# A hybrid encoder block with gathered experts: one gather of u and v per expert in place of two

## The chip, the cores and the metric

The kernel runs on one core of a Trainium2 chip. The metric is the device time of one execution in microseconds (us). The core has five engines with their own lists of instructions: TensorE (PE in the profile, its weight loads PEld), VectorE (DVE), ScalarE (ACT), GpSimd (POOL) and SyncE (SP), and 16 DMA engines that they share. Before the change three runs took 1909.45, 1913.01 and 1919.91 us; their median is 1913.01.

## The reference

512 tokens of width 1024 go through attention and a gated delta rule, a projection with a residual, a norm, and then the PEER mixer, with which the change deals. It scores each token against 2 x 128 keys in each of 8 heads, picks the 16 best of 128 x 128 experts, and adds up their v rows, each weighted by the gelu of the token's product with the expert's u row:

```python
s_top, i_top = lax.top_k(scores, PEER_TOPK)
...
f_s, f_i = lax.top_k(cand.reshape(T, PEER_HEADS, PEER_TOPK * PEER_TOPK), PEER_TOPK)
experts = jnp.take_along_axis(cand_idx.reshape(T, PEER_HEADS, PEER_TOPK * PEER_TOPK), f_i, axis=-1)
gates = jax.nn.softmax(f_s, axis=-1)
...
uc = u_tab[ec]
hid = jax.nn.gelu(jnp.einsum('td,ted->te', xc, uc).astype(F32), approximate=False)
vc = v_tab[ec]
return jnp.einsum('te,ted->td', (gc * hid).astype(vc.dtype), vc)
```

So each of 128 tokens of a tile needs 8 x 16 = 128 u rows and 128 v rows of 1024 floats (4 KB) each. A last norm follows.

## The kernel before, in words

Up to about 500 us the kernel works on attention and the delta rule, which the change leaves alone. Then the 512 tokens are four tiles of 128. Tiles 0 and 3 are *gathered*: for each token the 16 experts of a head are read by index. Tiles 1 and 2 are *dense*: all 16384 experts are multiplied with them on TensorE, in 64 pairs of 128-key rows, and the chosen ones are kept by a matrix of gates (GA on chip for one tile, spilled to HBM and read back in parts, GB, for the other).

The gathered part is written as groups g of 16 positions s. A group is one head of one gathered tile, so there are 16 groups with rows; row r = 16 g + s has 128 tokens' rows, 128 x 4 KB = 0.5 MB for u and as much for v. In position (g, s):

- GpSimd issues the u gather of row r (L1114) and, one group later, the v gather of row r - 16 (L1120), by turns in one list. There are four u buffers and four v buffers. A u buffer is free after its dot, a v buffer after it was added.
- VectorE makes the dot of u row r with the tokens (`dot`, L1450). Once a group it searches the experts of the next group (`top_experts`, L1329 to L1376, at s = 4, after the dot and before the addition), and makes the group's 16 weights (`weights`, L1463) at s = 1 of the next group, after ScalarE's gelu of all 16 dots.
- A v row is added a group later: in groups 1 to 3 by TensorE (`v_sum`, L1657), with a diagonal matrix of the weights that ScalarE makes (`diag`); after that by VectorE (`acc`, L1479) in position s + 2. The first XH = 3 groups of v rows go to TensorE, and the loop has a 17th block of positions, with v rows and no dots.

Beside this, in group 1 VectorE picks the experts of the dense tiles (`pick`, `decode`, L1402 to L1412; `pick_gates`, L1420, waits for an exponential of ScalarE), while TensorE makes the queries (`query`, L1616; 128x256 moving for a tile pair "ab", 128x128 for "c" and "d") and scores (L1629), which ScalarE copies out; in groups 2 and 3 VectorE spreads the gates (`spread_i`, L1440 and L1443), TensorE turns them into tiles (`g_tile`, L1649) and ScalarE stores them. Four of the dense pairs' hidden products (`hid`, L1669) are made there ahead, in one piece each.

From position 64 the *sweep* runs: TensorE takes `hid(n + 4)` and `gather_v(n)` (L1682) in turn for 64 pairs; ScalarE makes the gelu, VectorE multiplies with the gates (`pair`, L1493 and L1495) at fixed positions, one pair every 3.25 positions. The pairs' keys come through SyncE's queue, 1 MB for u and 1 MB for v each, in two buffers. All orders are written out by hand; no scheduler moves anything.

## Time and profile before

The profiled execution took 1911.03 us; its span is 1909.1 us.

| what | value |
|---|---|
| TensorE matmul busy | 1708.2 us, 89% |
| VectorE busy | 1200.0 us, 63% |
| ScalarE busy | 328.0 us, 17% |
| GpSimd busy | 729.2 us, 38% |
| gathers, POOL's DMA queue | 268.48 MB, 38.0% of 16 engines' span |
| loads and stores, SP's DMA queue | 182.98 MB, 24.8% |
| u rows on the chain that ended last | 24% of the span |

The page cuts the span into 40 equal slices of 47.7 us. Tenths of busy time (9 is 90% or more), and what the DMA engines moved:

```profile
PE   6999799988978985786989999899999899899997
DVE  4633443543478885877875676666666766766665
DMA  8000000005064342476789999998999999999997
GB/s 319 1 1 1 1 1 1 1 1 195 29 233 166 106 133 96 145 282 270 238 321 399 363 375 371 344 385 340 362 402 376 365 382 362 365 383 370 384 359 257
```

A digit is a mean over a slice and does not say who waits for whom; for that there are the waits (engine, line, what it waited for, us in total, times, longest) and the timeline (start, length, engine, line, operation, output and input, count, and in brackets the idle time before it and its releaser).

### The profile page before, as it was taken

The numbers are of one execution on the slowest core, as the hardware profiler recorded it, in microseconds if no ns is written. First come the engines' busy times: TensorE is split into PE (matmuls) and PEld (weight loads), VectorE is DVE, ScalarE is ACT, GpSimd is POOL, SyncE is SP. The second block draws the span as 40 slices with busy tenths as digits, with TensorE's granted clock in tenths as the row PEclk, the third lists the DMA queues.
The fourth block names the chain that finished last, engine by engine and source line by source line (L and its number), as shares of the span: only waits on it lengthen the run. The fifth ranks groups of instructions, "written<-read, shape, count | busy, mean of one in ns | idle before, by whom it ended". The sixth has DMA issues, their size and how long they took to land.

```text
span 1909.1 us, 20176 instructions
## 1 busy us (share of the span) xinstructions
PE 1708.2 (89%) x7114; PEld 1151.9 (60%) x7114; DVE 1200.0 (63%) x2712; ACT 328.0 (17%) x572; POOL 729.2 (38%) x656
## 2 busy tenths in 40 slices
PE   6999799988978985786989999899999899899997
PEld 3455578778555774564656665565666566566663
DVE  4633443543478885877875676666666766766665
ACT  3213123222121111432520010000100100100001
POOL 0001644633051121343644445335454454454443
PEclk9999799999989998898999999999999899999999
DMA  8000000005064342476789999998999999999997
GB/s 319 1 1 1 1 1 1 1 1 195 29 233 166 106 133 96 145 282 270 238 321 399 363 375 371 344 385 340 362 402 376 365 382 362 365 383 370 384 359 257
DMA packets 117412, 452.74 MB, mean 237 GB/s; under 512 B 11456, under 2 KB 16832, under 8 KB 108608
## 3 DMA queue, kind: packets, MB, share of 16 engines
q0 software_dynamic: 73856, 268.48, 38.0%
q1 hardware_dynamic: 43456, 182.98, 24.8%
q8 instruction: 57, 0.93, 0.2%
q14 instruction: 43, 0.35, 0.1%
HBM read 440.92 MB, written 10.49 MB: 236 GB/s over the span
## 4 chain that ended last, share of the span: by engine, by line
PE 36%; DMA 25%; DVE 18%; issue 11%; POOL 8%; ACT 2%; DVEq 1%; POOLq 0%; SPq 0%; ACTq 0%
DMA R<-in_peer_u,SMALL 24%; POOL R L1120 5%; PE PS L1616 5%; PE PS L760 4%; DVE H L1479 3%; PE PS L907 3%; PE PS L1657 3%; PE PS L1669 3%; PE PS L1682 2%; PE PS L915 2%; DVE R L1450 2%; PE PS L919 2%; PE PS L788 1%; DVE R L1440 1%; PE PS L1649 1%
## 5 line engine op out<-in xcount | busy, mean ns | idle before, releaser
L1120 POOL DMA_INDIRECT R<-in_peer_v,SMALL x256 | 308.7, 1206 | 672.3 <-DVE H L1479 396.9
L1682 PE MATMUL PS<-R,R1B 128*128 128x512 f32 x1024 | 467.1, 611 | 52.7 <-DVE R1B L1495 48.0
L1669 PE MATMUL PS<-MIXT,R 128*128 128x256 f32 x2048 | 452.9, 379 | 2.4 <-ACT MIXT L1127 2.4
L1669 PEld LDWEIGHTS PS<-MIXT,R 128*128 128x128 f32 x2048 | 389.1, 190 | 81.2 <-issue 31.5
L1682 PEld LDWEIGHTS PS<-R,R1B 128*128 128x128 f32 x1024 | 199.0, 196 | 287.8 <-issue 279.0
L1114 POOL DMA_INDIRECT R<-in_peer_u,SMALL x256 | 276.9, 1082 | 174.5 <-issue 75.3
L1479 DVE SCALAR_TENSOR_TENSOR H<-R,SMALL,H 128x1024 f32<-128x1024 f32 x208 | 267.0, 1284 | 17.9 <-DMA R<-in_peer_v,SMALL 15.3
L1450 DVE CUSTOM_DVE_ANT_1 R<-R,MIXT 128x1024 f32<-128x1024 f32 x128 | 156.7, 1225 | 187.6 <-DMA R<-in_peer_u,SMALL 187.1
L1450 DVE CUSTOM_DVE_ANT_0 R<-R,R1B 128x1024 f32<-128x1024 f32 x128 | 156.4, 1225 | 118.2 <-DMA R<-in_peer_u,SMALL 116.5
L1649 PE MATMUL PS<-R 128*128 128x128 f32 x512 | 77.8, 306 | 48.0 <-DVE R L1443 47.9
L1657 PE MATMUL PS<-R,MIXT 128*128 128x512 f32 x192 | 98.3, 637 | 23.6 <-ACT MIXT L1127 19.4
L1649 PEld LDWEIGHTS PS<-R 128*128 128x128 f32 x512 | 70.3, 213 | 71.4 <-DVE R L1443 66.3
L1127 ACT ACTIVATE SMALL<-SMALL 128x16 f32<-128x16 f32 (+3 forms) x41 | 8.7, 215 | 574.0 <-DVE SMALL L1450 332.5
L356 POOL TENSOR_TENSOR R1B<-R1B,CONST 128x512 f32<-128x512 f32 x56 | 73.5, 1330 | 67.4 <-PE PS L907 53.3
L1127 ACT ACTIVATE R1A<-PS 128x512 f32<-128x512 f32 x64 | 66.6, 1065 | 116.0 <-PE PS L1649 116.0
L1127 ACT ACTIVATE MIXT<-PS 128x512 f32<-128x512 f32 (+1 forms) x66 | 39.0, 605 | 242.8 <-DVE R1B L1495 236.2
L1657 PEld LDWEIGHTS PS<-R,MIXT 128*128 128x128 f32 x192 | 35.2, 203 | 54.3 <-ACT MIXT L1127 28.4
L760 PE MATMUL PS<-MIXT,R1A 128*128 128x512 f32 x144 | 63.9, 593 | 2.1 <-DVE MIXT L508 2.1
L365 ACT ACTIVATE R1B<-PS 128x512 f32<-128x512 f32 x62 | 37.0, 597 | 160.6 <-PE PS L907 106.8
L301 POOL TENSOR_TENSOR R1A<-R,SMALL 128x128 f32<-128x128 f32 x4 | 2.0, 514 | 163.1 <-PE PS L788 163.0
L708 DVE TENSOR_TENSOR R1B<-R1B,PS 128x256 f32<-128x256 f32 x40 | 16.9, 421 | 70.3 <-PE PS L919 70.3
L1616 PE MATMUL PS<-R1B,R1A 128*128 128x128 f32 x512 | 59.9, 275 | 1.1 <-ACT R1B L1127 1.1
(268 smaller groups left out, 2028.4 us busy)
## 6 DMA issues: line engine op xcount, KB each, us to landing
R<-in_u_keys SPq DMA_DIRECT2D x64, 1024.0 KB, 8.0
R<-in_peer_v SPq DMA_DIRECT2D x64, 1024.0 KB, 8.8
R1A<-in_peer_wq SPq DMA_DIRECT2D x2, 4096.0 KB, 17.6
g_spill<-R1A SPq DMA_DIRECT2D x2, 4096.0 KB, 15.7
CONST<-g_spill SPq DMA_DIRECT2D x16, 512.0 KB, 11.2
R1A<-in_w_in SPq DMA_DIRECT2D x4, 1152.0 KB, 9.5
R1A<-in_w_out SPq DMA_DIRECT2D x2, 2048.0 KB, 10.1
R<-in_peer_u,SMALL POOLq DMA_INDIRECT x256, 7.9
```

Source lines behind the costliest of these rows:

```text
L356: nc.gpsimd.tensor_tensor(h4(LO[d]), h4(A[d][:, 0:512]), over_rows(cmat[f"off_{D_}{l}"], NH), ALU.mult).then_inc(sem("level" + D_), 1)
L760: ins = mm(PS[:, c % 2, :], w_in_at(k, c0, c0 + P), n1T[:, k, :], start=k == 0, stop=k == KD - 1)
L1114: pool.indirect_dma_start(UR[s % UN], None, peer_u[0], bass.IndirectOffsetOnAxis(ap=EXPERT[g % 3][:, s:s + 1], axis=0)) \
L1120: pool.indirect_dma_start(VR[s % VN], None, peer_v[0], bass.IndirectOffsetOnAxis(ap=EXPERT[(g - 1) % 3][:, s:s + 1], axis=0)) \
L1127: return nc.scalar.activation(out, in_, f, **kw).then_inc(sem(name), 1)
L1450: v.tensor_tensor_reduce(out=u, in0=u, in1=N2[tile_of(g)], scale=1.0, scalar=0.0, op0=ALU.mult, op1=ALU.add, accum_out=HID[g % 2][:, s:s + ...
L1479: v.scalar_tensor_tensor(out=H[:, t, :], in0=VR[s % VN], scalar=WGT[g % 2][:, s:s + 1], in1=H[:, t, :], op0=ALU.mult, op1=ALU.add).then_in ...
L1616: ins = mm(PS[:, 6 + n % 2, w_ * w:w_ * (w + 1)], WQ[j // NH][:, k, cols(2 * (j % NH) + w)], x2t[:, k, :], start=k == 0, stop=k == KD - 1)
L1649: ins = mm(PS[:, 2 + q % 2, cols(k)], OJ[q % 2][:, k, :], OI[q % 2][:, k, :], start=True, stop=True)
L1657: ins = mm(PS[:, c, :], DG[r % DN], VR[s % VN][:, 512 * c:512 * c + 512], start=r == 0, stop=r == TOPK * XH - 1)
L1669: ins = mm(PS[:, 4 + n % 4, 2 * P * i:2 * P * (i + 1)], u[:, i, k, :], N2TD[:, k, :], start=k == 0, stop=k == KD - 1)
L1682: ins = mm(PS[:, 2 * c + half, :], w[:, i, c, :], vd[:, i, 512 * half:512 * half + 512], start=False, stop=n == PAIRS - 1 and i == 1)
```

## The change

u and v of an expert stand next to each other in one table, `uv_rows`, laid out before the launch, 8 KB a row. One gather (1 MB) brings both. There are four buffers of 8 KB, freed when the v half has been added. The gate is normalised once a group ahead of its rows (`gate`). ScalarE makes each row's weight right after its dot (`row_weight`: gelu of one column, then a copy scaled by the gate). The row is added in the position after its dot: group 0 by VectorE, groups 1 to 3 by TensorE in the same position as the dot, the others by VectorE. So the block without dots is gone, there are 256 positions and not 272, and a pair of the sweep comes every 3 positions. The last four of TensorE's 20 queries of group 1 go into group 2, and the hidden products ahead of the sweep are cut into eight parts each. The norm of tile 0's result moves into the middle of group 8.

```diff
-UN, VN, DN = 4, 4, 8
+RN, DN = 4, 8
...
-XH = 3
+XH = 4
 AHEAD = 4
-HID_AT = [(2, 5), (2, 13), (3, 4), (3, 10)]
-SWEEP_FROM = (XH + 1) * TOPK
+HID_PARTS = 8
+HID_FROM, HID_TO = 2 * TOPK + 4, 4 * TOPK
+SWEEP_FROM = XH * TOPK
...
 QUERIES = [("c", 0), ("c", 1), ("ab", 0), ("ab", 1), ("c", 2), ("ab", 2), ("ab", 3), ("ab", 4), ("c", 3)] \
-    + [("ab", j) for j in range(5, PH)] + [("c", j) for j in range(4, PH)] + [("d", j) for j in range(PH)]
+    + [("ab", j) for j in range(5, PH)] + [("c", j) for j in range(4, PH)] \
+    + [("d", (j + NH) % PH) for j in range(PH)]
...
-        UR = [R2[:, D * j:D * (j + 1)] for j in range(UN)]
-        VR = [R2[:, D * (UN + j):D * (UN + j + 1)] for j in range(VN)]
+        ROW = [R2[:, 2 * D * j:2 * D * (j + 1)] for j in range(RN)]
+        UR, VR = [r[:, 0:D] for r in ROW], [r[:, D:2 * D] for r in ROW]
...
-            span = TOPK * (2 * PH + 1) - SWEEP_FROM
+            span = TOPK * 2 * PH - SWEEP_FROM
             return [n for n in range(PAIRS) if SWEEP_FROM + n * span // PAIRS == p]
+
+        def parts_at(p):
+
+            parts = AHEAD * HID_PARTS
+            return [n for n in range(parts) if HID_FROM + n * (HID_TO - HID_FROM) // parts == p]
...
+            def free(r):
+
+                if r < TOPK:
+                    hold("v_acc", r + 1)
+                elif r < TOPK * XH:
+                    hold("v_sum", r + 1 - TOPK)
                 else:
-                    hold("v_acc", row - TOPK * XH)
...
-            for g in range(2 * PH + 1):
-                if g < 2 * PH:
-                    hold("experts", g + 1)
+            for g in range(2 * PH):
+                hold("experts", g + 1)
                 for s in range(TOPK):
                     r = TOPK * g + s
-                    if g < 2 * PH:
-                        if r >= UN:
-                            hold("u_dot", r + 1 - UN)
-                        pool.indirect_dma_start(UR[s % UN], None, peer_u[0],
-                                                bass.IndirectOffsetOnAxis(ap=EXPERT[g % 3][:, s:s + 1], axis=0)) \
-                            .then_inc(sem(f"u_row{s % UN}"), 16)
-                    if g:
-                        if r - TOPK >= VN:
-                            v_free(r - TOPK + 1 - VN)
-                        pool.indirect_dma_start(VR[s % VN], None, peer_v[0],
-                                                bass.IndirectOffsetOnAxis(ap=EXPERT[(g - 1) % 3][:, s:s + 1], axis=0)) \
-                            .then_inc(sem(f"v_row{s % VN}"), 16)
+                    if r >= RN:
+                        free(r - RN)
+                    pool.indirect_dma_start(ROW[r % RN], None, uv_rows,
+                                            bass.IndirectOffsetOnAxis(ap=EXPERT[g % 3][:, s:s + 1], axis=0)) \
+                        .then_inc(sem(f"row{r % RN}"), 16)
...
-            def gelu(g):
-                act.wait_ge(sem("u_dot"), TOPK * (g + 1))
-                act_(GEL[g % 2], HID[g % 2], ACT.Gelu, "gelu")
+            def row_weight(g, s):
+
+                if s == 0:
+                    act.wait_ge(sem("gate"), g + 1)
+                act.wait_ge(sem("u_dot"), TOPK * g + s + 1)
+                nc.scalar.activation(GEL[g % 2][:, s:s + 1], HID[g % 2][:, s:s + 1], ACT.Gelu)
+                act.drain()
+                act_(WGT[g % 2][:, s:s + 1], GEL[g % 2][:, s:s + 1], ACT.Copy, "weight", scale=GATE[g % 2][:, s:s + 1])
...
-                    act.wait_ge(sem("weight"), g + 1)
+
+                r = TOPK * (g - 1) + s
                 if r >= DN:
                     act.wait_ge(sem("v_sum"), r + 1 - DN)
+                act.drain()
                 act_(DG[r % DN], ident, ACT.Copy, "diag", scale=WGT[g % 2][:, s:s + 1])
...
+            gates(1)
+            row_weight(0, 0)
+            row_weight(0, 1)
             rms(2)
             root(1)
             root(2)
+            row_weight(0, 2)
+            row_weight(0, 3)
             normed(1)
             normed(2)
+            for s in (4, 5, 6):
+                row_weight(0, s)
             queries(2)
+            row_weight(0, 7)
             scores(2)
+            for s in (8, 9, 10):
+                row_weight(0, s)
             queries(3)
+            row_weight(0, 11)
             scores(3)
-            gates(1)
-            gelu(0)
+            for s in range(12, TOPK):
+                row_weight(0, s)
             act.wait_ge(sem("out_mm"), T)
             rms(3)
...
+                    row_weight(g, s)
+                    if g < XH:
+                        diag(g, s)
                     if g == 1:
-                        if 1 <= s < 12:
+                        if s:
                             scores(3 + s)
-                        if s < 12:
...
+                        if s == 12:
+                            normed(3)
+                        queries(4 + s)
+                        if s == 14:
                             picked_gates(2)
                     if g == 2:
-                        if s == 0:
-                            scores(len(QUERIES) - 1)
+                        if s < 5:
+                            scores(19 + s)
+                        if s < 4:
+                            queries(20 + s)
...
-                    if s == 8 and g + 1 < 2 * PH:
+                    if s == 6 and g + 1 < 2 * PH:
                         gates(g + 1)
...
+                if g >= 2:
+                    dve.wait_ge(sem("weight"), TOPK * (g - 1))
                 v.tensor_scalar(GATE[par], BEST, BEST[:, 0:1], None, ALU.subtract).then_inc(sem("gate_arg"), 1)
...
+                v.tensor_scalar(GATE[par], GATE[par], gsum[par], None, ALU.mult).then_inc(sem("gate"), 1)
...
             def acc(g, s):
                 r, t = TOPK * g + s, tile_of(g)
-                dve.wait_ge(sem(f"v_row{s % VN}"), 16 * (r // VN + 1))
-                if r > TOPK * XH:
-                    dve.wait_ge(sem("v_acc"), r - TOPK * XH)
-                v.scalar_tensor_tensor(out=H[:, t, :], in0=VR[s % VN], scalar=WGT[g % 2][:, s:s + 1], in1=H[:, t, :],
+                done = r if g == 0 else r - TOPK * (XH - 1)
+                dve.wait_ge(sem("weight"), r + 1)
+                if done:
+                    dve.wait_ge(sem("v_acc"), done)
+                v.scalar_tensor_tensor(out=H[:, t, :], in0=VR[r % RN], scalar=WGT[g % 2][:, s:s + 1], in1=H[:, t, :],
                                        op0=ALU.mult, op1=ALU.add).then_inc(sem("v_acc"), 1)
...
-            for g in range(2 * PH + 1):
+            for g in range(2 * PH):
+                gate(g)
...
+                    dot(g, s)
+                    if (g, s) == (XH, 1):
+                        add_sums()
+                    if r and (r - 1 < TOPK or r - 1 >= TOPK * XH):
+                        acc((r - 1) // TOPK, (r - 1) % TOPK)
+                    if (g, s) == (0, 1):
+                        residual(2)
+                        rms(2)
+                    if (g, s) == (0, 3):
+                        normed(1)
+                        normed(2)
...
                         spread_i(2 * (TOPK * (g - 2) + s) + 1)
                     for n in pairs_at(TOPK * g + s):
                         pair(n)
-                if g > XH:
-                    acc(g - 1, 14)
-                    acc(g - 1, 15)
-                if g == PH + 1:
-                    dve.wait_ge(sem("finb_in"), 16)
-                    finish(0, H[:, 0, :], 0)
+                    if (g, s) == (PH, 10):
+                        dve.wait_ge(sem("finb_in"), 16)
+                        finish(0, H[:, 0, :], 0)
+            acc(2 * PH - 1, TOPK - 1)
...
             def v_sum(g, s):
-                r = TOPK * g + s
-                pe.wait_ge(sem("diag"), r + 1)
-                pe.wait_ge(sem(f"v_row{s % VN}"), 16 * (r // VN + 1))
+                r, k = TOPK * g + s, TOPK * (g - 1) + s
+                pe.wait_ge(sem("diag"), k + 1)
                 for c in range(2):
-                    ins = mm(PS[:, c, :], DG[r % DN], VR[s % VN][:, 512 * c:512 * c + 512],
-                             start=r == 0, stop=r == TOPK * XH - 1)
+                    ins = mm(PS[:, c, :], DG[k % DN], VR[r % RN][:, 512 * c:512 * c + 512],
+                             start=k == 0, stop=k == TOPK * (XH - 1) - 1)
...
-            def hid(n):
-
-                pe.wait_ge(*since(f"u_keys{n % 2}", 16 * (n // 2 + 1)))
-                if n >= 4:
...
+                steps = [(i, k) for i in range(2) for k in range(KD)]
+                if part is not None:
+                    steps = steps[2 * part:2 * part + 2]
+                for i, k in steps:
+                    ins = mm(PS[:, 4 + n % 4, 2 * P * i:2 * P * (i + 1)], u[:, i, k, :], N2TD[:, k, :],
+                             start=k == 0, stop=k == KD - 1)
```

VectorE's list at the end of the program, where R is the row buffers and H the result, before: the last two dots (the first ISA row of each is the dot, the next reads its sum) and the first part of what follows.

```order
L1450 ISA R,SMALL<-R,MIXT 128x1024 [waits u_row2]
L1450 ISA SMALL 128x1
L1479 SCALAR_TENSOR_TENSOR H<-R,SMALL,H 128x1024 [waits v_acc,v_row0]
L1450 ISA R,SMALL<-R,MIXT 128x1024 [waits u_row3]
L1450 ISA SMALL 128x1
L1479 SCALAR_TENSOR_TENSOR H<-R,SMALL,H 128x1024 [waits v_acc,v_row1]
L1493 TENSOR_TENSOR R1B<-MIXT,R1A 128x2x128 [waits conv_tp,silu]
L1495 TENSOR_TENSOR R1B<-MIXT,CONST 128x2x128 [waits w_qkv0_in]
L1479 SCALAR_TENSOR_TENSOR H<-R,SMALL,H 128x1024 [waits v_acc,v_row2]
L1479 SCALAR_TENSOR_TENSOR H<-R,SMALL,H 128x1024 [waits v_acc,v_row3]
L1458 RECIPROCAL R1B<-R1B 128x1 [waits gate_exps]
L1463 SCALAR_TENSOR_TENSOR SMALL<-SMALL,R1B 128x16 [waits gelu]
```

Now the same place, from the last dots to the closing norm:

```order
L1489 SCALAR_TENSOR_TENSOR H<-R,SMALL,H 128x1024 [waits v_acc,weight]
L1503 TENSOR_TENSOR R1B<-MIXT,R1A 128x2x128 [waits conv_tp,silu]
L1505 TENSOR_TENSOR R1B<-MIXT,CONST 128x2x128 [waits w_qkv1_in]
L1463 ISA R,SMALL<-R,MIXT 128x1024 [waits row2]
L1463 ISA SMALL 128x1
L1489 SCALAR_TENSOR_TENSOR H<-R,SMALL,H 128x1024 [waits v_acc,weight]
L1463 ISA R,SMALL<-R,MIXT 128x1024 [waits row3]
L1463 ISA SMALL 128x1
L1489 SCALAR_TENSOR_TENSOR H<-R,SMALL,H 128x1024 [waits v_acc,weight] x2
L1510 TENSOR_SCALAR R1B<-R1B 128x1 [waits y_act]
L1512 RECIPROCAL R1B<-R1B 128x1 [waits y_act]
```

Before, 16 additions and the weights of the whole group stand behind the last dot, with v rows of their own to wait for; now the last two additions stand directly behind it.

ScalarE's list in group 0, from the copies of the two transposed tiles (MIXT) over the copies of two queries (R1B, 128x512) and their scores to the gelu of the whole group:

```order
L1127 ACTIVATE MIXT<-PS 128x8x128 [waits n2t_mm] x2
L1127 ACTIVATE R1B<-PS 128x512 [waits score_mm,q_mm]
L1127 ACTIVATE R<-PS 128x256 [waits score_mm]
L1127 ACTIVATE R<-PS 128x256
L1127 ACTIVATE R1B<-PS 128x512 [waits score_mm,q_mm]
L1127 ACTIVATE R<-PS 128x256 [waits score_mm]
L1127 ACTIVATE R<-PS 128x256
L1127 ACT_TABLE_LOAD
L1127 ACTIVATE SMALL,R1B<-SMALL 128x16 [waits gate_arg]
L1127 ACT_TABLE_LOAD
L1127 ACTIVATE SMALL<-SMALL 128x16 [waits u_dot]
L1127 ACTIVATE MIXT,SMALL<-H 128x4x256 [waits h_sum,out_mm]
```

Now, from the fifth row weight on: L1175 is the gelu of one column, the L1128 row on 128x1 behind it the weight.

```order
L1175 ACTIVATE SMALL<-SMALL 128x1 [waits u_dot]
L1128 ACTIVATE SMALL<-SMALL 128x1
L1175 ACTIVATE SMALL<-SMALL 128x1 [waits u_dot]
L1128 ACTIVATE SMALL<-SMALL 128x1
L1175 ACTIVATE SMALL<-SMALL 128x1 [waits u_dot]
L1128 ACTIVATE SMALL<-SMALL 128x1
L1128 ACTIVATE R1B<-PS 128x512 [waits score_mm,q_mm]
L1175 ACTIVATE SMALL<-SMALL 128x1 [waits u_dot]
L1128 ACTIVATE SMALL<-SMALL 128x1
L1128 ACTIVATE R<-PS 128x256 [waits score_mm]
L1128 ACTIVATE R<-PS 128x256
L1175 ACTIVATE SMALL<-SMALL 128x1 [waits u_dot]
```

Each row weight now stands between the copies that TensorE's queries need, and one of them (row 7) stands behind a query's copy.

## Rows read from the trace of the kernel before

**Rows 1.** Stages: busy us (count) of each engine, granted clock, DMA share, GB/s

```profile
565.00:758.00 193.00, 156.44 (x870) 121.47 (x869) 148.52 (x531) 34.06 (x81) 37.37 (x37) 0.96 0.39 127
758.00:957.00 199.00, 159.72 (x760) 115.02 (x760) 159.91 (x461) 75.38 (x104) 89.91 (x62) 0.89 0.68 238
957.00:1855.00 898.00, 842.10 (x2862) 548.05 (x2863) 600.02 (x1096) 75.07 (x126) 417.97 (x380) 0.97 0.96 369
1855.00:1909.00 54.00, 41.59 (x104) 19.71 (x102) 30.95 (x38) 6.95 (x13) 18.49 (x15) 0.94 0.74 270
```

**Rows 2.** Waits of the sweep, 957 to 1855 us: total us, times, longest

```profile
DVE R L1450 <- DMA R<-in_peer_u,SMALL: 277.9, 130, 5.2
...
PE PS L1682 <- DVE R1B L1495: 48.0, 12, 7.5
```

**Rows 3.** Timeline of TensorE: a query, the first pair, the last pairs

```profile
582.79 3.73 PE L1616 MATMUL PS<-R1B,R1A 128*128 128x128 f32 x32
...
971.57 7.07 PE L1669 MATMUL PS<-MIXT,R 128*128 128x256 f32 x32
978.47 1.88 PE L1682 MATMUL PS<-R,R1B 128*128 128x512 f32 x4
...
1859.87 13.90 PE L1682 MATMUL PS<-R,R1B 128*128 128x512 f32 x32
...
1892.40 8.83 PE L1682 MATMUL PS<-R,R1B 128*128 128x512 f32 x16 [2.91 <-DMA R<-in_peer_v]
```

**Rows 4.** Timeline of GpSimd in the sweep, two gathers of one loop

```profile
1474.12 0.94 POOL L1120 DMA_INDIRECT R<-in_peer_v,SMALL  x1 [2.63 <-DVE H L1479]
1475.37 0.94 POOL L1114 DMA_INDIRECT R<-in_peer_u,SMALL  x1 [0.30 <-issue]
```

**Rows 5.** Landings: u rows in the sweep, in group 0; whole run, median last

```profile
DMA to landing us min/median/max: 5.2/8.5/14.7
...
DMA to landing us min/median/max: 4.3/5.3/5.9
...
R<-in_u_keys SPq DMA_DIRECT2D x64, 1024.0 KB, 8.0
...
R<-in_peer_v,SMALL POOLq DMA_INDIRECT x256, 7.0
```

**Rows 6.** Timeline of VectorE around the search for experts in group 11

```profile
1503.64 1.22 DVE L1450 CUSTOM_DVE_ANT_1 R<-R,MIXT 128x1024 f32<-128x1024 f32 x1 [1.90 <-DMA R<-in_peer_u,SMALL]
...
1513.90 1.28 DVE L1479 SCALAR_TENSOR_TENSOR H<-R,SMALL,H 128x1024 f32<-128x1024 f32 x1
...
1523.89 1.23 DVE L1450 CUSTOM_DVE_ANT_1 R<-R,MIXT 128x1024 f32<-128x1024 f32 x1 [3.31 <-DMA R<-in_peer_u,SMALL]
```

**Rows 7.** Timeline of VectorE at the end: last dot, a wait, last addition, norm

```profile
1852.15 1.23 DVE L1450 CUSTOM_DVE_ANT_1 R<-R,MIXT 128x1024 f32<-128x1024 f32 x1 [0.47 <-DMA R<-in_peer_u,SMALL]
...
1873.61 1.28 DVE L1479 SCALAR_TENSOR_TENSOR H<-R,SMALL,H 128x1024 f32<-128x1024 f32 x1 [3.85 <-DMA R<-in_peer_v,SMALL]
...
1895.20 1.28 DVE L1479 SCALAR_TENSOR_TENSOR H<-R,SMALL,H 128x1024 f32<-128x1024 f32 x1 [0.84 <-DMA R<-in_peer_v,SMALL]
1897.70 0.15 DVE L1500 TENSOR_SCALAR R1B<-R1B 128x1 f32<-128x1 f32 x1 [1.22 <-ACT R L1127]
```

**Rows 8.** Waits of group 1, 565 to 758 us

```profile
DVE R1B L1420 <- ACT SMALL L1127: 22.1, 1, 22.1
```

**Rows 9.** Waits of groups 2 and 3, 758 to 957 us

```profile
DVE R L1440 <- PE PS L1649: 22.7, 5, 6.6
```

**Rows 10.** Timeline of ScalarE in groups 0 and 1

```profile
558.65 0.60 ACT L1127 ACTIVATE R1B<-PS 128x512 f32<-128x512 f32 x1 [10.23 <-PE PS L1616]
...
571.22 0.21 ACT L1127 ACTIVATE SMALL<-SMALL 128x16 f32<-128x16 f32 x1
...
571.55 1.28 ACT L1127 ACT_TABLE_LOAD   x1
...
588.84 1.06 ACT L1127 ACTIVATE MIXT<-H 128x1024 f32<-128x1024 f32 x1 [15.78 <-DVE H L1307]
```

108 lines of the change are left out of this document (36 added, 72 removed).

## The prediction

> **What bounds the kernel now.** I read the page first, then the engines stage by stage, then the waits of the long last stage, then the timeline of one stretch of it. The profiled execution took 1911.03 us, of which 1909.1 are the span: 1.9 us lie around it. It is 2 us below the median of the three runs, 1913.01, so the sum is made against 1911.03 and the step to the median is within what is rounded. A change below about 0.5% (9.6 us) can't be told from none here.
>
> The stages are cut at the first dot of a group. [Rows 1] has group 1 (565 to 758 us), groups 2 and 3 (758 to 957), then the sweep, in which the 192 u rows of groups 4 to 15 go beside the dense pairs (957 to 1855), and a tail (1855 to 1909) in which only v rows and the last pairs are left. In the sweep TensorE is busy 842 of 898 us, but the DMA engines are busy at 0.96 of their time, at 369 GB/s, in the same window. VectorE is busy two thirds of it. Which of them leads is told by the waits [rows 2]: VectorE waits 277.9 us for u rows, in 130 pieces; TensorE waits 48.0 us for VectorE's weights (L1495); VectorE never waits for TensorE there. So the rows pace VectorE and VectorE paces TensorE, whose own pace is near: a pair is 6.9 us of L1669 (978.47 less 971.57) and 6.9 us of L1682 (half of 13.90) [rows 3], and 13.8 us for 3.25 positions are 4.24 us a position, against 898/192 = 4.68 measured.
>
> How the rows pace themselves is seen in one loop [rows 4]. POOL keeps one order: v gather, u gather, v gather. The v gather waits for the buffer that an accumulation (L1479) frees; the u gather behind it needs nothing but stands behind it. Accumulation ends, v gather (0.94) and u gather (0.94) with 0.30 between, the u row lands a median 8.5 us after its issue [rows 5], dot 1.2, accumulation 1.3: that is 1.25 + 8.5 + 2.6, some 12.4 us, and it is three positions long, so 4.1 us a position. Once a group the search for experts stops VectorE [rows 6]: the dot before it starts at 1503.64, the addition behind it at 1513.90, so the search takes 9.1 us, and the third dot after it waits 3.31 us for its row, whose gather stood behind the held v gather. From the group starts at 957 and 1855 over 12 groups a group takes 74.8 us.
>
> **The tail.** After the last dot (1852.15) the kernel has 16 more positions without dots. VectorE alternates accumulations of 1.28 us with waits of up to 3.85 us for v rows, and the last accumulation starts at 1895.20 [rows 7]. TensorE's last pair starts at 1892.40 [rows 3].
>
> **What the change removes.** (a) All of position block 16 goes: u and v arrive together, so the last accumulation follows the last dot. By [rows 7], from 1855 to 1897, this is some 42 us of wall, and with the finish of 12 us (1897 to 1909) left over the new tail should be about 12 us. The 64 pairs then have to fit into 192 positions, one each 3 positions, so TensorE needs 13.8/3 = 4.6 us a position, above the 4.24 of before and just under the 4.68 that the rows give now. (b) 256 of 512 gathers on POOL. POOL is not full (418 of 898 us), so what this buys is only the 1.25 us between the v gather's start and the u gather's in the loop, if latency rules the loop: 1.25/3 = 0.4 us a position. (c) L1420's wait of 22.1 us in group 1 [rows 8], in which VectorE stands until TensorE and ScalarE have gone through all 20 queries of that group: four of them now come in group 2, and the exponential that VectorE waits for is placed one position earlier. (d) the 6.9 us lumps of four hidden products in groups 2 and 3: VectorE's waits for L1649's tiles are 22.7 us [rows 9], and they go in large part.
>
> **What it adds, before the sweep.** Group 0's 16 accumulations now lie on VectorE: 16 x 1.28 = 20.5 us. Between dots come ScalarE's two small operations per row. No row shows that pair; the nearest is one ACTIVATE on 128x16 at 0.21 us [rows 10], so it is 0.4 us plus a drain, bounded by 0.4 and by 1.5 us a row (the small operation after a table load of 1.28). I take 0.7. In steady state it lies under the next dot (1.2 us) and costs nothing; in group 0 it is not covered, since ScalarE's list interleaves it with the two queries: the weight of row 7 comes after query 2, that of row 11 after query 3. Query 2 ended on TensorE at 558.6 [rows 10], query 3 some 9 us later; both move some 6 us later since the norms before them wait for three accumulations and two more table loads. So row 7's weight is ready at about 566, row 12's at about 576, and the rows after it come at the pace of their landing: group 1 starts near 590 and not at 565, 25 us later. Group 1's first v_sum on TensorE waits for ScalarE, which waits for the residual (L1307, ended at 588.8) that VectorE reaches in that group's fourth position: it moves from 592 to about 617. VectorE is the full engine there (148.5 of 193 us busy, and of the rest 22.1 is the stall of c), so its 25 us are lost, 22 come back, and I add 10 us for the new coupling: a row's buffer is now free only after TensorE's v_sum of the same position, and in group 1 the two engines wait for each other by turns. Group 2 starts about 13 us late. Groups 2 and 3: four queries more at 3.7 us each (14.8, L1616 at 582.79 [rows 3]), the hidden products in pieces beside a VectorE that is busy 160 of 199 us, less most of the 22.7 us of (d): 0, between -15 and +20. Before the sweep: **+13 us**, between -10 and +35.
>
> **The sweep.** Three paces are close. By bytes: 898 x 369 GB/s is 331.4 MB, the tail's 54 x 270 is 14.6; less the 16 v gathers of 0.52 MB that move ahead of the sweep, 8.4, 337.6 MB remain. At 369 GB/s they take 915 us, 4.77 us a position. By TensorE: 4.6 a position, 882 us, less the four hidden products made ahead (27.6): 854; at the window's mean clock of 0.97 880 us. By the loop: acc, gather 0.94, landing, dot, acc, again three positions, since a row is freed one position after its own dot and feeds the dot three later. The landing of 1 MB isn't in the trace. It is not under 5.2 us, the shortest u row of 0.5 MB, nor over 7.0 + 8.5 = 15.5, both halves in a row [rows 5]. The nearest is the pair v, u of now, from the issue of the first to the landing of the second: 1.25 + 8.5 = 9.75 us. I take 9.5: (9.5 + 0.2 + 2.5)/3 = 4.1 us a position. The search now stands behind the accumulation: 2.5, search 9.1, 2.5 and a landing are 24 us for four positions, so a group takes 12 x 4.1 + 24 = 73 us, 4.6 a position. What the u half costs by lying idle until the accumulation, the shared landing gives back. The largest of the three counts, and it is the bytes': **915 us** from 970 to 1885.
>
> The Trainium skill (DMA: Bandwidth & Descriptors, Anatomy of one DMA) gives a gather about 2.0 us plus its bytes at 436 GB/s. By it, as an estimate, 1 MB lands 1.2 us after 0.5 MB, not twice as late; the shortest landing of this trace (4.3 us for 0.5 MB, group 0, [rows 5]) is above its 3.2 us. With it the loop would stay shorter than the bytes' pace, as in the sum.
>
> The same page (Queues, rings and completion order) has each DMA engine take turns between queues by packets. A gather of larger packets would by that take more from the key loads. The key loads land in 8.0 us [rows 5], against three blocks of 6.9 between the release of their buffer and its next use, so they could give some; it would change who waits, not the bytes.
>
> Sum: 957 + 13 + 915 + 12 = 1897 span, 1899 with what lies around. The gathers' packets of 8 KB instead of 4 may run a little nearer to the engines' limit (some slices of the page, in the table above, show 385 to 402 GB/s at the same 9 in ten), so I set the sweep 4 us shorter: **1895 us**.
>
> **The rivals.**
> 1. *TensorE's pace*: the fabric is not the wall, only the loop was. For it: slices at 402 GB/s; 1.25 us less in the loop; packets twice as large. Against it: 0.96 busy. Sweep 880 at the clock of now from its first product (971.6 [rows 3], + 13), finish 10: 984.6 + 880 + 10 + 1.9 = 1877; at full clock 1851.
> 2. *The start eats the gain*: the coupling in groups 0 to 3 costs 30, not 13. For it: ScalarE now waits for VectorE's dot ahead of each query copy, so three engines go in lockstep. Then 957 + 30 + 911 + 12 + 1.9 = 1912: no difference.
> 3. *The held row* (slower): the buffer of 8 KB is kept from landing until the accumulation a position later. For it: four buffers, and each now waits for two uses. If 1 MB lands in 12.4 us, well inside my bounds, three positions take 15.1 us, the block with the search 26.7, a group 12 x 5.03 + 26.7 = 87 us and the sweep 1045: 957 + 13 + 1045 + 12 + 2 = 2029. In general a group takes 5L + 25 us; the sweep may take 927 us, 77.3 a group, before the gain is gone, so the point is a landing of 10.4 us. Against it: by the same count the loop then keeps 10.4 x 1.05/4.77 = 2.3 MB of rows on the way at once, where now it is (8.5 + 7.0) x 0.52/4.68 = 1.7 MB, so the engines would be as full as now. A landing that long is a sign that the bytes rule, not a cause.
> 4. *Not what it says*: a row of 8 KB is written as two descriptors and a gather takes POOL 1.9 us instead of 0.94. Then the loop has 1 us more, a group 78 us, the sweep 932: 957 + 13 + 932 + 12 + 2 = 1916.
>
> **How the numbers follow.** The forecast (1895) has 0.42, TensorE's pace 0.18, the start 0.20, the held row 0.15 (half of it near its threshold, 1920 to 1950), the descriptors 0.05. Faster: the first two, less 0.02 for the forecast's upper edge: 0.58. Same: that 0.02, 0.17 of the start and 0.04 of the descriptors: 0.23. Slower: 0.15 and the 0.03 and 0.01 left of those: 0.19. The range reaches down to rival 1 at full clock, 1851, and up to the slow cases' near end: 1851 to 1932. The likeliest case alone has 1880 to 1905.
>
> **What would show it.** In the new profile: last accumulation within 3 us of the last dot and the span ending some 12 us later; the first dot of group 4 near 970; 256 gathers at 0.94 to 1.2 us; the landing of a row between 8.5 and 10.4 us; GB/s of the sweep at 365 to 380; VectorE's waits on rows still the largest of the sweep, TensorE's on L1495's successor smaller than 48 us. Wrong would be: a sweep over 930 us, a wait of VectorE on TensorE's pairs, or group 4 starting after 990.

## The result, and the profile of the changed kernel

The change makes the kernel 3.3% faster: a median of 1852.92 us (1850.52 to 1853.4, 4 runs) against 1916.46 (1909.45 to 1921.76, 4 runs), a ratio of 0.967 with a 95% interval of 0.963 to 0.971. The forecast was 1895. The direction was right and the time lies at the low edge of the range (1851), but 42 us under the forecast: a gain of 18 us was forecast (on 1913.01, the median of three runs), and 64 was measured. The profiled execution took 1853.4 us with a span of 1851.6; before it was 1911.03 with 1909.1, so 57.5 us of span are to be accounted for.

The stages of the changed kernel, cut in the same way as [rows 1] (busy us and count of each engine in the order TensorE, its weight loads, VectorE, ScalarE, GpSimd; then granted clock, DMA share, GB/s):

```profile
588.00:758.00 170.00, 125.01 (x705) 101.42 (x703) 148.73 (x532) 38.00 (x98) 19.86 (x18) 0.89 0.39 141
758.00:957.00 199.00, 165.75 (x866) 123.36 (x867) 160.61 (x458) 98.15 (x177) 31.61 (x31) 0.91 0.61 232
957.00:1837.00 880.00, 866.92 (x2972) 564.95 (x2970) 599.44 (x1104) 164.31 (x499) 207.37 (x189) 0.99 0.96 383
1837.00:1851.00 14.00, 0.00 (x0) 0.00 (x0) 7.92 (x13) 5.54 (x12) 0.00 (x0) 0.55 0.28 113
```

Against [rows 1]: group 1 starts 22 us later and is 22 us shorter (by its first dots, 587.1 and 757.9, for 564.9 and 757.9); groups 2 and 3 take 199 us as before; the sweep starts where it did (957) and is 18 us shorter, with TensorE busy 867 of 880 us; the tail shrinks from 54 to 14 us. By the first and last dots themselves: start of group 4 +0.8 (956.8 to 957.6), 192 positions of dots 895.4 to 878.9 (-16.5), what comes after the last dot 57 to 15 (-42). That is the whole 57.5.

The largest waits of the sweep, 957 to 1837 us (who waited, for whom: total us, times, longest):

```profile
POOL R L1121 <- DVE H L1489: 641.6, 183, 11.2
DVE R L1463 <- DMA R<-in_uv_rows,SMALL: 247.8, 130, 9.4
...
DVE R1B L1503 <- ACT MIXT L1128: 18.7, 8, 3.6
...
PE PS L1692 <- DMA R<-in_peer_v: 7.7, 2, 5.4
```

TensorE's 48.0 us of waiting for VectorE's weights [rows 2] are gone, and in the pairs all that is left is 7.7 us for the last value keys. VectorE still waits some 248 us for rows, not much less than before, and the loop of the rows hardly waits for the pairs: 18.7 us in 8 pieces for what ScalarE makes of the hidden products (L1503), and for TensorE itself only GpSimd's 4.0 us on the last sum of group 3. So the rows no longer hold TensorE up, and TensorE does not hold the rows up either.

TensorE's timeline late in the sweep (start, duration, line):

```profile
1757.10 7.07 PE L1678 MATMUL PS<-MIXT,R 128*128 128x256 f32 x32
1764.00 7.03 PE L1692 MATMUL PS<-R,R1B 128*128 128x512 f32 x16
1770.87 7.07 PE L1678 MATMUL PS<-MIXT,R 128*128 128x256 f32 x32
1777.78 7.03 PE L1692 MATMUL PS<-R,R1B 128*128 128x512 f32 x16
```

The pairs follow each other every 13.77 us with no gap. The first hidden product of the sweep starts at 972.0 and the last pair ends at 1836.1: 864 us for 60 hidden and 64 output products, where 124 x 6.89 = 854 and the wait of 7.7 make 862. Before, the same 124 products ran from 971.6 to 1901.2, 930 us. TensorE is full.

The rows are full too. The last pair ends at 1836.1 and the last dot starts at 1836.6, and the chain that ended last, followed back from the last instruction, runs over the rows and not over TensorE's pairs (L1678, L1692), which are missing from it:

```profile
DMA R<-in_uv_rows,SMALL 31%; DVE H L1489 6%; PE PS L762 4%; PE PS L1663 4%; PE PS L1623 3%; PE PS L909 3%; PE PS L917 2%; PE PS L921 2%; PE PS L1656 2%; DVE R L1463 2%; PE PS L790 1%; PE PS L772 1%; PE PS L738 1%; PE PS L1595 1%; ACT R1A L1128 1%
```

TensorE's own pace is 13.77 us for three positions, 73.4 us for a group of 16; the groups took a mean of 74.0. The sweep of the changed kernel is thus a tie of two paths. In e6 below, whose sweep has the same orders, the chain of that stretch runs over TensorE's pairs instead (48.2% and 47.5% of it).

The end on VectorE (start, duration, line; in brackets the idle time before and what ended it), to be read beside [rows 7]:

```profile
1834.15 1.23 DVE L1463 CUSTOM_DVE_ANT_1 R<-R,MIXT 128x1024 f32<-128x1024 f32 x1 [9.42 <-DMA R<-in_uv_rows,SMALL]
1836.58 1.23 DVE L1463 CUSTOM_DVE_ANT_1 R<-R,MIXT 128x1024 f32<-128x1024 f32 x1
...
1839.49 1.28 DVE L1489 SCALAR_TENSOR_TENSOR H<-R,SMALL,H 128x1024 f32<-128x1024 f32 x1 [0.47 <-DVE H L1489]
1841.99 0.15 DVE L1510 TENSOR_SCALAR R1B<-R1B 128x1 f32<-128x1 f32 x1 [1.22 <-ACT R L1128]
```

The last addition starts 2.9 us after the last dot, where it was 43 us. Ahead of the dot before the last VectorE waits 9.42 us, as the gather for it, issued at 1819.2, takes 14.9 us, the longest of the sweep (landing view, 957 to 1840 us). That is not in every execution: in the repeat e12 no wait for a row in the sweep is longer than 6.2 us.

```profile
DMA to landing us min/median/max: 5.7/9.3/14.9
```

A row of 1 MB lands in a median of 9.3 us; half of it took 8.5 [rows 5].

### The profile page after: what moved, and what is told of

It reads as the page before. It is cut to its first block, busy times and chain, and to the rows that moved or that the text cites. A ratio compares the mean times of both kernels' runs of the same rounds, so it can differ in the third digit from the quotient of the medians.

```text
span 1851.6 us, 20420 instructions
## 1 busy us (share of the span) xinstructions
PE 1683.7 (91%) x7114; PEld 1146.5 (62%) x7114; DVE 1196.8 (65%) x2712; ACT 454.1 (25%) x1073; POOL 423.7 (23%) x400
## 4 chain that ended last, share of the span: by engine, by line
PE 31%; DMA 31%; DVE 21%; issue 9%; ACT 4%; POOL 2%; DVEq 1%; ACTq 0%; POOLq 0%; SPq 0%
DMA R<-in_uv_rows,SMALL 31%; DVE H L1489 6%; PE PS L762 4%; PE PS L1663 4%; PE PS L1623 3%; PE PS L909 3%; PE PS L917 2%; PE PS L921 2%; PE PS L1656 2%; DVE R L1463 2%; PE PS L790 1%; PE PS L772 1%; PE PS L738 1%; PE PS L1595 1%; ACT R1A L1128 1%
## 5 line engine op out<-in xcount | busy, mean ns | idle before, releaser
L1121 POOL DMA_INDIRECT R<-in_uv_rows,SMALL x256 | 280.2, 1095 | 1086.9 <-DVE H L1489 687.2
L1692 PE MATMUL PS<-R,R1B 128*128 128x512 f32 x1024 | 451.6, 594 | 7.7 <-DMA R<-in_peer_v 7.7
L1678 PE MATMUL PS<-MIXT,R 128*128 128x256 f32 x2048 | 456.5, 379 | 0.0
L1678 PEld LDWEIGHTS PS<-MIXT,R 128*128 128x128 f32 x2048 | 387.0, 190 | 77.2 <-issue 28.9
L1692 PEld LDWEIGHTS PS<-R,R1B 128*128 128x128 f32 x1024 | 195.1, 191 | 228.8 <-issue 216.4
L1175 ACT ACTIVATE SMALL<-SMALL 128x1 f32<-128x1 f32 x256 | 51.9, 203 | 750.3 <-DVE SMALL L1463 750.2
L1663 PE MATMUL PS<-R,MIXT 128*128 128x512 f32 x192 | 102.9, 663 | 41.6 <-ACT MIXT L1128 41.6
L1656 PEld LDWEIGHTS PS<-R 128*128 128x128 f32 x512 | 70.3, 201 | 51.6 <-DVE R L1456 34.0
L1656 PE MATMUL PS<-R 128*128 128x128 f32 x512 | 71.6, 285 | 31.5 <-DVE R L1456 31.5
L1128 ACT ACTIVATE SMALL<-SMALL 128x1 f32<-128x1 f32 (+2 forms) x281 | 80.7, 288 | 49.8 <-DVE SMALL L1304 24.7
L1128 ACT ACTIVATE R1A<-PS 128x512 f32<-128x512 f32 x64 | 67.8, 1060 | 89.5 <-PE PS L1656 89.5
L1623 PEld LDWEIGHTS PS<-R1B,R1A 128*128 128x128 f32 x512 | 60.2, 196 | 2.3 <-ACT R1B L1128 1.3
L1595 PE MATMUL PS<-R1A,MIXT 128*128 128x512 f32 x128 | 59.1, 618 | 0.9 <-DVE MIXT L1311 0.9
```

The lines of the kernel that those rows point to most:

```text
L1121: pool.indirect_dma_start(ROW[r % RN], None, uv_rows, bass.IndirectOffsetOnAxis(ap=EXPERT[g % 3][:, s:s + 1], axis=0)) \
L1128: return nc.scalar.activation(out, in_, f, **kw).then_inc(sem(name), 1)
L1595: ins = mm(PS[:, 2 * (t % 2) + half, :], MIXT[:, k, tok(t)], WO[:, k, 512 * half:512 * half + 512], start=k == 0, stop=k == KD - 1)
L1623: ins = mm(PS[:, 6 + n % 2, w_ * w:w_ * (w + 1)], WQ[j // NH][:, k, cols(2 * (j % NH) + w)], x2t[:, k, :], start=k == 0, stop=k == KD - 1)
L1656: ins = mm(PS[:, 2 + q % 2, cols(k)], OJ[q % 2][:, k, :], OI[q % 2][:, k, :], start=True, stop=True)
L1663: ins = mm(PS[:, c, :], DG[k % DN], VR[r % RN][:, 512 * c:512 * c + 512], start=k == 0, stop=k == TOPK * (XH - 1) - 1)
```

## The experiments

The questions, in the order in which they came up. Theory L: the sweep before was held by the loop of gathers on GpSimd, and the changed one is held by TensorE. The first half was borne out, the second only in part. Theory B, the forecast's: bytes, at some ceiling near what the engines moved. Every ratio is to the kernel before on the same chip; the medians of before on these chips lie between 1912.8 and 1919.6 us, so the ratios compare better than the microseconds. "Dots" is the time from group 4's first dot to the last dot, in the profiled execution; GB/s and DMA share are those of the stretch 1000 to 1800 us.

| run | median us | ratio (95%) | group 4 starts | dots | GB/s, share |
|---|---|---|---|---|---|
| before | 1916.46 | 1 | 956.8 | 895.4 | 372, 0.96 |
| changed | 1852.92 | 0.967 (0.963-0.971) | 957.6 | 878.9 | 389, 0.97 |
| e1 | 1898.93 | 0.989 (0.984-0.994) | 970.5 | 905.5 | 374, 0.97 |
| e2 | 1837.62 | 0.956 (0.951-0.962) | 941.4 | 829.4 | 398, 0.99 |
| e3 | 1838.73 | 0.957 (0.951-0.963) | 958 | 863.8 | 393, 0.97 |
| e4 | 1923.83 | 1.002 (0.999-1.005) | 955.7 | 912.3 | 362, 0.93 |
| e5 | 1859.79 | 0.972 (0.969-0.976) | 969.4 | 875.4 | 387, 0.97 |
| e6 | 1856.74 | 0.971 (0.969-0.973) | 961.5 | 872.8 | 390, 0.97 |
| e7 | 1809.78 | 0.947 (0.945-0.948) | 916.8 | 829.4 | 393, 0.98 |
| e8 | 2076.33 | 1.085 (1.083-1.088) | 994.0 | 1063.3 | 323, 0.87 |
| e9 | 1840.44 | 0.961 (0.956-0.966) | 956.1 | 866.0 | 392, 0.99 |
| e10 | 1839.93 | 0.961 (0.955-0.966) | 948.8 | 874.6 | 389, 0.97 |
| e11 | 1852.99 | 0.967 (0.960-0.973) | 949.3 | 848.5 | 392, 0.98 |
| e12 | 1852.00 | 0.966 (0.961-0.971) | 960.6 | 876.4 | 389, 0.97 |
| e13 | 1807.34 | 0.943 (0.939-0.948) | 915.1 | 831.9 | 392, 0.98 |

The kernels whose sweep has the changed kernel's orders (changed, e5, e6, e10, e12) need 872.8 to 878.9 us for the dots, so a few microseconds there say nothing.

### Is it the merged row? (e1, e9)

e1 is the changed kernel with the row fetched in two gathers of 4 KB into the same buffer, under one semaphore:

```diff
-                    pool.indirect_dma_start(ROW[r % RN], None, uv_rows, ...).then_inc(sem(f"row{r % RN}"), 16)
+                    for part, table in ((UR, peer_u), (VR, peer_v)):
+                        pool.indirect_dma_start(part[r % RN], None, table[0], ...).then_inc(sem(f"row{r % RN}"), 16)
...
-                dve.wait_ge(sem(f"row{r % RN}"), 16 * (r // RN + 1))
+                dve.wait_ge(sem(f"row{r % RN}"), 32 * (r // RN + 1))
```

> The changed kernel, but each row comes in two gathers of 4 KB a token again, u then v, into the halves of the same 8 KB buffer; order, buffers and the 256 positions stay. Theory P (packets: the packets of 8 KB raised what the DMA engines can move, and before the bytes were the wall at packets of 4 KB): the sweep moves 338 MB at some 372 GB/s, 908 us and not 879, so about 1880 us. Theory L (loop: what held the rows before was GpSimd's second issue in the loop of three positions): a row lands 1.25 us later, a group takes 5 x 1.25 = 6 us more where the loop binds, from the slack it has under TensorE's pace: about 1890 to 1905 us. Theory T (only the tail was the gain, both gathers are equal): 1853 us.

Measured 1899, 46 us slower than with one gather. Its sweep (columns as in [rows 1]), and the landing of its v halves in the same stretch:

```profile
970.00:1876.00 906.00, 870.33 (x2961) 566.36 (x2960) 601.16 (x1104) 164.21 (x498) 405.48 (x379) 0.98 0.96 372
...
DMA to landing us min/median/max: 4.3/8.8/12.0
```

The same bytes, at a DMA share of 0.96 as in the changed kernel, go at 372 GB/s and not 383: the share was equal and the throughput was not. A dot waits for both gathers here, so the extra issue of 1.25 us lies in the loop of three positions. Of the 39 us by which the span is longer, 13 lie ahead of group 4 and 27 in the dots.

e9 gives the two gathers a semaphore each: the dot waits for u alone, the addition and TensorE's sum for v.

```diff
+                    pool.indirect_dma_start(UR[r % RN], None, peer_u[0], ...).then_inc(sem(f"row{r % RN}"), 16)
+                    pool.indirect_dma_start(VR[r % RN], None, peer_v[0], ...).then_inc(sem(f"v_row{r % RN}"), 16)
...
+                dve.wait_ge(sem(f"v_row{r % RN}"), 16 * (r // RN + 1))
```

> As e1_split (two gathers of 4 KB a token into one buffer), but the dot waits for the u half alone and the addition for the v half, each with a semaphore of its own. Packets, bytes and GpSimd's work are those of e1_split. Loop theory: the second issue and landing no longer stand ahead of the dot, so the loop is as long as with the merged row or shorter; TensorE sets the sweep again: 1850 to 1862 us. Packet theory (packets of 8 KB are what helps): it stays near e1_split, 1885 to 1900 us.

Measured 1840, 12 us below the merged row; the two intervals (0.956 to 0.966 and 0.963 to 0.971) overlap a little. Its sweep (columns as in [rows 1]), two of its waits (957 to 1822 us) and the chain that ended last:

```profile
956.00:1822.00 866.00, 857.64 (x2956) 561.84 (x2957) 599.28 (x1101) 163.73 (x497) 403.08 (x379) 1.00 0.98 389
...
DVE R L1466 <- DMA R<-in_peer_u,SMALL: 187.0, 109, 4.8
...
DVE R1B L1507 <- PE PS L1697: 43.5, 19, 5.9
...
PE PS L1683 23%; PE PS L1697 22%; PE PS L762 5%; PE PS L1668 4%; PE PS L1627 4%; PE PS L909 3%; DMA R<-in_peer_u,SMALL 3%; PE PS L917 2%; PE PS L921 2%; PE PS L1660 2%; PE PS L790 2%; PE PS L738 1%; PE PS L772 1%; PE PS L1599 1%; ACT R1A L1131 1%
```

VectorE waits 61 us less for rows and 43.5 us for TensorE's pairs, for which it had no wait in the changed kernel, and the chain now runs over the pairs (L1683, L1697): the rows run ahead, and here TensorE alone is the pace, with 866.0 us of dots. So the row of 8 KB is not what made the kernel faster: two gathers with semaphores of their own do at least as well. It saves 46 us only against two gathers with a joint one.

### What held the sweep before? (e2, e4)

e2 is the kernel before, with both tables, its 272 positions and its tail; only the v gather stands one place later in GpSimd's list, so that the addition for which it holds up the u gather behind it is one position older, and the loop four positions long instead of three:

```diff
-                    if g:
-                        if r - TOPK >= VN:
-                            v_free(r - TOPK + 1 - VN)
-                        pool.indirect_dma_start(VR[s % VN], None, peer_v[0], ...)
+                q = p - TOPK - 1
+                if q >= 0:
+                    if q >= VN:
+                        v_free(q + 1 - VN)
+                    pool.indirect_dma_start(VR[q % VN], None, peer_v[0], ...)
```

> The kernel before, but in GpSimd's list each v gather stands one place later, so that the u gather no longer stands behind a v gather that waits for the addition three positions ago. Bytes and packets are those of before. Theory L: the loop gets four positions long instead of three, the rows stop pacing the sweep, which goes from 898 towards TensorE's 880: total 1875 to 1895 us. Theory P: bytes at 4 KB packets are the wall, sweep unchanged, 1905 to 1920 us.

Measured 1837.6, better than any of the expectations and 15 us faster than the changed kernel. The sweep (columns as in [rows 1]):

```profile
941.00:1771.00 830.00, 820.71 (x2847) 541.47 (x2847) 596.10 (x1093) 74.94 (x124) 437.74 (x380) 0.99 0.99 399
```

This settles the first half. Packets of the same 4 KB that went at 369 GB/s [rows 1] go at 399 in a kernel that differs in nothing but the order of one list. Of the 8%, about half is the share (0.96 to 0.99) and half are the packets, of which one took a mean of 0.168 us before and takes 0.162 here. So neither the share of 0.96 nor the rate beside it was a limit. GpSimd's timeline shows where the wait stands now, to be read beside [rows 4]:

```profile
1481.82 1.29 POOL L1113 DMA_INDIRECT R<-in_peer_u,SMALL  x1 [0.30 <-issue]
...
1484.30 0.94 POOL L1120 DMA_INDIRECT R<-in_peer_v,SMALL  x1 [1.20 <-DVE H L1479]
1485.56 0.94 POOL L1113 DMA_INDIRECT R<-in_peer_u,SMALL  x1 [0.31 <-issue]
```

The v gather still waits for an addition, here for 1.20 us. Over the sweep, first before (957 to 1855 us), then in e2 with VectorE's wait for u rows (941 to 1771 us):

```profile
POOL R L1120 <- DVE H L1479: 383.4, 108, 12.7
...
POOL R L1120 <- DVE H L1479: 275.9, 93, 12.2
...
DVE R L1450 <- DMA R<-in_peer_u,SMALL: 183.8, 111, 3.9
```

A u row may take longer than before (median 10.9 us against 8.5 [rows 5]) while VectorE waits less for it (277.9 us before, [rows 2]). The dots take 829.4 us, 4.32 a position, near the 4.24 of TensorE's pairs. The sweep gives 66 us, and group 4 starts 15 us earlier as well.

e4 takes half of the output products' work off TensorE in the kernel before:

```diff
-                for half in range(2):
+                for half in range(2 if n == PAIRS - 1 else 1):
```

> The kernel before with the same half of gather_v's products left out. By all theories in which rows pace the sweep of before (loop or bytes) it stays within 10 us of before: 1900 to 1920 us. If TensorE's near-full list paced it, it falls by 20 us or more.

Measured 1.002 times before. TensorE was not the pace there, and with e2 neither were the bytes; what is left is the loop, which e2 changed and nothing else.

### Where is the next wall? (e3, e11, e8)

e3 is the edit of e4 on the changed kernel.

> The changed kernel with half of the products of gather_v left out in all pairs but the last (columns 512 to 1023 of each half of the result are not summed), so TensorE needs 10.3 us a pair instead of 13.8, 3.4 us a position. If TensorE is the bound of the new sweep, it gets shorter until the next wall: by the bytes at 0.97 of 405 GB/s 860 us, by the loop (a group 5 x 9.3 + 25 = 71.6 us) 859 us, so about 1830 us in all. If the bytes or the rows bind already, it stays at 1850 to 1855 us.

Measured 1839, 14 us below the changed kernel (0.951 to 0.963 against 0.963 to 0.971). Its sweep (columns as in [rows 1]) and TensorE's two waits in it:

```profile
958.00:1822.00 864.00, 693.95 (x2454) 487.49 (x2453) 598.81 (x1103) 164.13 (x498) 199.90 (x189) 0.92 0.96 390
...
PE PS L1678 <- ACT MIXT L1128: 131.5, 39, 10.8
...
PE PS L1692 <- DVE R1B L1505: 31.2, 7, 8.8
```

With TensorE busy 694 and not 867 us, a group still takes 73.2 us (74.0 with the full products), and now TensorE waits 163 us for what hangs on VectorE. That fits the loop: 5L + 25 with the landing L = 9.4 is 72. So the rows alone (e3) need 863.8 us of dots and TensorE alone (e9) 866.0, and in the five kernels where both are full it is 873 to 879. Where these last 10 us come from is not shown: VectorE's waits for the pairs' side are 18.7 us in e3 as in the changed kernel, and what fell are its waits for rows, 247.8 to 231.2 us.

e8 gives the row three buffers instead of four (`RN, DN = 3, 8`), which shortens the loop to two positions.

> The changed kernel with three row buffers of 8 KB and not four. The loop of a row is then two positions long. Loop theory: with fewer rows on the way a row lands in 7 to 8 us, two positions take 7.5 + 2.7 = 10.2 us, 5.1 a position, with the search for experts a group takes about 14 x 5.1 + 20 = 91 us against TensorE's 73.5, so the sweep takes some 1090 us and the whole 2040 to 2080 us. If bytes were the wall, fewer buffers would cost little: under 1900 us.

Measured 2076, a group of 89.9 us:

```profile
994.00:2057.00 1063.00, 916.39 (x2960) 590.78 (x2961) 600.33 (x1101) 163.72 (x497) 199.34 (x190) 0.93 0.85 318
...
DMA to landing us min/median/max: 5.3/7.2/11.2
```

The count of the loop holds here as well (91 expected), and the landing falls to 7.2 us when fewer rows are on the way. That is the held row of rival 3, brought about on purpose: the buffers decide whether this change gains.

e11 puts the light TensorE on e2, where the DMA engines stand at 0.99.

> e2_shift (the kernel before with v gathers one place later) with half of gather_v's products left out in all pairs but the last. With TensorE light and the loop four positions long, what is left is the bytes: they moved at 398 GB/s and 0.99 busy in e2_shift, so if the DMA engines are now the wall the sweep gains at most 1 to 2%: a group 68.5 to 70 us, total 1815 to 1838 us. If they are not, groups fall below 67 us and the total below 1805 us.

Neither expectation was met: 1853, which is 15 us slower than e2 with the full products. The dots take 848.5 us at 390 GB/s and a share of 0.98:

```profile
949.00:1798.00 849.00, 682.76 (x2396) 476.23 (x2397) 595.61 (x1093) 74.89 (x124) 428.91 (x379) 0.89 0.98 390
```

TensorE waits 150.0 us for VectorE's weights here (957 to 1820 us). That the sweep didn't get faster with TensorE out of the way suggests, and does not show, that in e2 the transfers are close to a limit. Why they move 2% less beside a TensorE that does less, and why group 4 starts 8 us later, was not found.

### The start (e5, e6, e10)

e5 puts each hidden product of groups 2 and 3 back in one piece (`if part % HID_PARTS == 0: hid(part // HID_PARTS)`).

> The changed kernel, with each of the four hidden products made ahead of the sweep in one piece of 6.9 us (positions 36, 43, 50, 57) and not in eight parts. If the pieces were what took VectorE's waits for tiles out of groups 2 and 3, the sweep starts 10 to 20 us later: 1863 to 1873 us. If TensorE's list, as long either way, sets these groups, no difference: 1850 to 1857 us.

Group 4 starts 12 us later, and VectorE's waits for L1656's tiles in groups 2 and 3 (758 to 965 us) are

```profile
DVE R L1453 <- PE PS L1656: 40.9, 30, 5.9
```

against 27.9 us in the changed kernel. These 13 us are about the 12 by which group 4 is late (9 against the repeat e12). In the total 7 remain, which this comparison can't tell from nothing (0.969 to 0.976 against 0.963 to 0.971).

e6 puts the four queries back into group 1.

> The changed kernel, with all 20 queries in group 1 as before, and the exponential for the dense gates behind them. If the stall of 22 us before VectorE's L1420 went because of the move, it comes back in part: TensorE needs some 19 us more in group 1 and VectorE waits 15 to 20 us, while groups 2 and 3 win up to 10 back: 1858 to 1873 us. If the stall went for another reason (VectorE's own later start), 1850 to 1856 us.

The stall that returns is

```profile
DVE R1B L1437 <- ACT SMALL L1128: 10.3, 1, 10.3
```

and not the 22.1 us of [rows 8]; group 2 starts at 768.1 instead of 757.9, and groups 2 and 3, relieved of the queries, give 6 of these 10 us back. The total is 4 us higher, which is within what the comparison can tell from nothing.

e10 moves the residual and norm of tile 3 two positions earlier, `(g, s) == (1, 1)` for `(1, 3)`, since ScalarE stands 25.7 us for it in group 1 of the changed kernel and TensorE 25.4 us for ScalarE.

> The changed kernel, with the residual and square sum of tile 3 in position (1, 1) of VectorE's list and not (1, 3). ScalarE stands before them with its whole list, so TensorE's first v_sum and the buffer of row 20 wait: the dot of (1, 4) starts 6 us later than VectorE could. Theory: these 6 us go, and the sweep starts 4 to 8 us earlier: 1845 to 1850 us. Rival: VectorE stalls as long at (1, 1) for TensorE's projection: no difference, 1851 to 1855 us.

ScalarE's wait falls to the row below (586 to 750 us), group 2 starts 8.6 us earlier, and the total falls by 13, more than the 4 to 8 expected, though its interval (0.955 to 0.966) touches that of the changed kernel:

```profile
ACT MIXT L1128 <- DVE H L1318: 11.4, 1, 11.4
```

The start explains 8.8 us of it (948.8 against 957.6). The other 4 lie in the dots of the sweep, where equal orders differ by as much.

### The parts put together (e7, e13) and a repeat (e12)

e7 is the kernel before with e2's order and the change's two other edits, the four queries moved out of group 1 and the hidden products in eighths:

```diff
-HID_AT = [(2, 5), (2, 13), (3, 4), (3, 10)]
+HID_PARTS = 8
+HID_FROM, HID_TO = 2 * TOPK + 4, 4 * TOPK
...
                     if g == 2:
-                        if s == 0:
-                            score(len(QUERIES) - 1)
+                        if s < 5:
+                            score(19 + s)
+                        if s < 4:
+                            query(20 + s)
```

> The kernel before with the v gathers one place later in GpSimd's list (as the run e2_shift) and, of the change, only what does not belong to the merged row: the four queries moved to group 2 with the exponential ahead of them, and the hidden products in eight parts. Loop theory: the sweep stays at TensorE's pace (about 830 us from the first dot of group 4 to the last), and the 22 us stall of group 1 goes without the 22 us that the additions of group 0 cost the changed kernel: the sweep starts 15 to 25 us before that of e2_shift, 1812 to 1824 us. If these parts only pay together with the merged row: 1832 to 1842 us.

Measured 1809.8, 0.947 of before and 43 us below the changed kernel. Its three stages (columns as in [rows 1]):

```profile
565.00:733.00 168.00, 142.76 (x752) 108.42 (x751) 148.16 (x531) 31.41 (x74) 38.73 (x35) 0.97 0.43 141
733.00:917.00 184.00, 160.48 (x868) 121.67 (x869) 160.26 (x461) 79.17 (x111) 95.03 (x63) 0.94 0.72 254
917.00:1746.00 829.00, 819.13 (x2845) 541.35 (x2844) 595.92 (x1091) 74.72 (x124) 441.31 (x380) 0.99 0.99 401
```

Group 1 starts at 565 as before, because group 0 holds no additions, and is 25 us shorter without the stall; groups 2 and 3 lose 15 more. The dots take 829.4 us, as in e2. The stretch behind the last dot is still 57 us long: e2's order without that tail was not tried.

e13 adds e10's edit to it, at position (1, 2).

> e7_shift_q_parts with the residual of tile 3 one position earlier, (1, 2) instead of (1, 3). VectorE then waits 2 to 3 us for TensorE's projection, and ScalarE and TensorE go on 5 us earlier. If TensorE's list sets group 1 there, 1803 to 1807 us; if VectorE's does, no difference or 3 us more: 1808 to 1814 us.

Measured 1807.3, 0.943 of before; the 2 us below e7 are less than can be told from nothing. e12 is the changed kernel again:

> The changed kernel itself once more, unchanged, on the chip of this call, since e9 and e10 ran against other runs of the kernel before. If e9's 1840 and e10's 1840 us are gains over the merged row, it takes 1848 to 1856 us here too; if the chip of that call was faster, 1838 to 1845 us.

1852.0 against 1852.92. It ran on another chip than e2, e9 and e10, so the ratios decide. The changed kernel has 0.963 to 0.971 and 0.961 to 0.971 in its two measurements; e2 (0.951 to 0.962) is clear of the first and touches the second, and e9 and e10 (up to 0.966) overlap both a little. What e9 and e10 gain is therefore likely and no more.

## Why the prediction was wrong, and where it held

By its own steps, against the sum 957 + 13 + 911 + 12 + 1.9:

1. **The tail, -42.** Right. 57 us after the last dot became 15 (12 were forecast behind the sweep), for the reason given: no v rows are left over. In the trace of before 19 additions run behind the last dot, three of them ahead of the group's weights; now there are two. No run takes away the tail alone.
2. **Group 0, +25, and the end of the stall, -22.** Right in place and nearly in size: +22 and -22. (Only some 10 of the latter are the moved queries', see 7; that VectorE itself comes to the place 22 us later is left for the rest.) Group 1's first dot is at 587.1 (forecast 590), the v_sum that waits for the residual at 616.7 (617), group 1 is 22 us shorter. The mechanism in group 0 shows on VectorE (start, duration, line): its additions stand between the dots and wait for ScalarE's weights.

```profile
537.80 1.28 DVE L1489 SCALAR_TENSOR_TENSOR H<-R,SMALL,H 128x1024 f32<-128x1024 f32 x1 [0.83 <-ACT SMALL L1128]
...
554.42 1.28 DVE L1489 SCALAR_TENSOR_TENSOR H<-R,SMALL,H 128x1024 f32<-128x1024 f32 x1 [1.80 <-ACT SMALL L1128]
...
564.47 1.28 DVE L1489 SCALAR_TENSOR_TENSOR H<-R,SMALL,H 128x1024 f32<-128x1024 f32 x1 [1.06 <-ACT SMALL L1128]
...
584.02 1.23 DVE L1463 CUSTOM_DVE_ANT_0 R<-R,R1B 128x1024 f32<-128x1024 f32 x1 [0.26 <-DMA R<-in_uv_rows,SMALL]
```

3. **"I add 10 us for the new coupling".** Failed, and with it the 3 us by which group 0 was priced too high: group 4 starts 0.8 us later, not 13. That the waits by turns would cost 10 us was argued and had no row behind it; groups 2 and 3 took 199.7 us, the 0 that was taken. Of the whole miss of 41.5 us in the span (1893 against 1851.6) this is 12.
4. **"The largest of the three counts, and it is the bytes': 915 us".** This is the step that failed, worth the other 29 us: 923 were forecast from group 4's start to the end, and it took 894.0 (the dots 878.9 for 911, the rest 15 for 12). The loop was priced well (a row in 9.3 us for 9.5, a group at 73, 876 for twelve, for the measured 74.0 and 878.9), TensorE's pairs were priced well (13.8 for 13.77), and the bytes were right (337.6 MB forecast for the sweep; 383 GB/s in 880 us are 337.0). What was wrong is the divisor. 369 GB/s beside a share of 0.96 was what the loop asked for, as e2 shows, and the trace held the warning that the prediction named and then set aside: slices of 385 to 402 GB/s at the same digit. The changed kernel ran at 383, e9 at 389, e2 and e7 at 399 and 401. Without the bytes' 915, the loop's 876 and TensorE's 880 would have been left, and both are within 3 us of the measured dots.
5. **Rival 1, TensorE's pace,** is half of what happened. Its condition held: the bytes were not the wall. Its pace is one of the two that tie, and the chain that ended last runs over the other, the loop. That its price at full clock, 1851, meets the measured time is luck in part: TensorE began its first product at 972.0 and not 984.6, needed 864 us and not 854, and 15 us came behind it instead of 10. The clock of the sweep was 0.99 instead of 0.97; in the sweep before, the granted clock fell to half seven times, each time behind a gap in TensorE's work of 2.0 to 7.5 us, and there are two such falls now.
6. **GpSimd, -1.25 us in the loop (b).** Right as it was counted. Between the addition that frees a buffer and the next dot lay two issues and a landing, 1.25 + 8.5 = 9.75 us; now a landing of 9.3 us, for which 9.5 were taken. As a group holds five landings (the 5L of rival 3), this is an estimate of some 2 us a group; measured from group 4's first dot to group 15's are 75.5 and 74.0. But it isn't the number of gathers that counts, as e9 with 512 of them is no slower, and e1 shows that the same issue costs 46 us where a dot waits for both gathers. What counts is how much of issue and landing lies between an addition and the dot that waits for it, and e2 spreads that path over four positions instead of three.
7. **The hidden products in pieces (d)** are worth 9 to 12 us at group 4's start (e5); **the queries (c)** 10 us at group 2's start and 4 at group 4's (e6), as the stall that returns is 10.3 us and the later groups give part of it back. In the total, 7 and 4 us, neither is clear of the spread.
8. **Rival 4** is out: a row of 8 KB is one gather of 0.94 us at the least and 1.10 in the mean, much as one of 4 KB (1.08 for u and 1.21 for v before).

```profile
L1121 POOL DMA_INDIRECT R<-in_uv_rows,SMALL x256 | 280.2, 1095 | 1086.9 <-DVE H L1489 687.2 <-PE PS L1663 319.7 <-DVE SMALL L1389 64.7
```

**Rival 3** didn't come about at four buffers and did at three (e8).

Of the signs that the prediction set for itself two failed: the rate (383 for 365 to 380) and the first dot of group 4 (957.6 for near 970). The last addition 2.9 us behind the last dot, the gathers, the landing (9.3) and the waits held. None of them could tell the bytes from a tie of the two other paths; TensorE's gaps would have.

## What to carry to other kernels

A DMA share of 0.96 is not a ceiling: look for slices of the same kernel that move more at the same share, and ask which loop issues the transfers. In an in-order list of gathers a wait ahead of one holds all behind it; before tables are merged, try moving the waiting one a place later, which here (e2) gave more than the whole change. An engine without gaps is not yet the pace: see whether the chain that ended last runs over it. And where several paces lie within a few per cent, forecast the pace that rests on durations of operations rather than the one that rests on a rate that was only seen.

## What the runs showed of the hardware

- The throughput into SBUF of this one core reached 399 to 401 GB/s over 830 us with gathers of 4 KB rows beside 1 MB key loads, at a DMA share of 0.99 (e2, e7). Cut in 40 slices of some 22 us, no sweep of before, changed, e2 and e9 has a slice above 425 GB/s, and each has one at 419 or more.
- A packet of 4 KB took a mean of 0.168 us at 369 GB/s (before) and 0.162 us at 399 (e2); one of 8 KB took 0.322 us (changed), all three for the gathers alone. Per byte the longer packet gains 4% on the first and 1% on the second. So the time of a packet of one size moves with what surrounds it, and the busy share counts this as work.
- GpSimd needs 0.94 us at the least for a gather whether its rows are 4 or 8 KB long, and twice the bytes land 0.8 us later in the median (9.3 in the changed kernel for 8.5 before, each under its own load). The Trainium skill (DMA: Bandwidth & Descriptors, Anatomy of one DMA) puts a fixed part of about 2.0 us on a transfer and the rest on bytes; by it, as an estimate, the second half megabyte is worth 1.2 us. The trace agrees in kind, and the medians under load are some 5 us above both of its sums.
- In the sweep before, TensorE's granted clock fell to half of full speed seven times, each time behind a gap of 2.0 to 7.5 us in its work; in the changed kernel's sweep it fell twice, behind gaps of 4.2 and 5.4 us.
- With half as many output products in all pairs but the last, e2's kernel took longer (e11, 0.960 to 0.973 for 0.951 to 0.962). This stays open.
